# A decoder layer with experts: six turnings of the normed x on VectorE instead of TensorE, and the turning of x at another place

## The chip, the cores and the metric

The kernel runs on one core of a Trainium2 chip. What is measured is the device time of one execution in microseconds (us). The core's engines are TensorE (PE in the profile, with its weight loads as PEld), VectorE (DVE), ScalarE (ACT), GpSimd (POOL) and SyncE (SP). Each has its own instruction stream, runs it in order, and waits for the others by semaphores. SyncE and GpSimd issue the transfers of this kernel (DMA).

## What is computed

The reference is one layer of a decoder over 1024 tokens of width 1024, in float32:

```python
u = rms_norm(x, mix_norm_w)
b_gate, c_gate, h, q, k, v = split(u @ w_in)            # 512, 512, 512, 512, 128, 128 columns
y_conv = b_gate * causal_conv3(c_gate * h, conv_w)
q, k = rms_norm per head of 64 (8 heads of q, 2 of k)
y_attn = sliding_window_attention(q, k, v, sinks)        # window 128, ALiBi, a sink per head
x = x + concat(rms_norm(y_conv), rms_norm(y_attn)) @ w_out
xn = rms_norm(x, ffn_norm_w)
x = x + moe_ffn(xn)   # 64 experts of width 256, 8 per token out of 4 of 8 groups, one shared expert
```

## The kernel before

The tokens are cut into eight tiles of 128. Each engine's stream is written out by hand, with a function `step(T, N, NN, B)` that the helper `front` calls for T = 0 to 6. In one step the tile T gets its attention and its output projection, N = T+1 its input projection, convolution and the norm of q and k, NN = T+2 has its x loaded and turned, and B = T-1 gets its residual sum x1, its second norm xn and its routing. NN is missing for T = 6, B for T = 0; the step T = 0 is called `first`. The last two tiles are called TB and TL; what is left of them after the front (TL's attention, TB's and TL's routing) is a stretch of its own, where the shared expert fills in on PE. Then the routed experts follow, in jobs of two half tiles of 64 tokens.

PE needs the tokens along the free dimension, so three things are turned in each tile: x (into `uT`), the concatenated y (into `yT`) and xn (into `xnT`). `yT` and `xnT` are the same buffer. There are two ways in the kernel:

- On PE: eight 128x128 transposes with the identity into the PSUM tile `psT`, and a copy out of PSUM. y goes this way (`t_y`, L834; DVE's `read_yT`, L1524, which multiplies by the norms' weights), and xn (`t_xn`, L850; ACT's `read_xn`, L1196).
- On DVE: x of the tiles 1 to 7 goes this way (`turn_x`, L1409): sixteen transposes, each of 32 partitions by 256 elements in blocks of 32x32, in two halves of eight instructions. x's column k*128+p lies in uT at [p, k], so that an instruction reads 32 neighbouring columns in a block. `scale_uT` (L1417) then multiplies uT by the norm's weight. In the routed stage `turn_rows` (L1680) turns gathered rows of xn, and `turn_h` (L1701) the experts' hidden values.

xn's column p*8+k goes to xnT at [p, k]: the router's weights and the experts' lie in that order. `router` reads xnT on PE, and SyncE stores it to DRAM (`store_xnT`) for the shared expert. GpSimd stores xn itself (`store`), from which the routed stage gathers.

PE's order in a step is: input projection of N, group 0; `scores(T)`; group 1; `t_xn(B)`; group 2; `t_p` (L808, the softmax's p turned); a part of group 3; `p_v`; `router(B)`; the rest of group 3 and half of group 4; `t_y(T)`; the rest of group 4; `out_project(T, 0)`; `t_qk(N)`; `position(B)`; `out_project(T, 1)`. All matrix products are recorded at the helper's line L759.

DVE's order is: residual sum `x1_add(B)` (L1536), mean for xn's norm (L1360) and `xn_scale(B)` (L1549); the first half of `turn_x(NN)`; the softmax `soft_a(T)` (L1483, reads the scores) and `soft_b(T)` (L1493 to L1498); the second half of `turn_x(NN)`; `u_mul(N)` (L1422, C*h); `conv(N)` (L1429 to L1436); `o_norm(T)` (L1504 to L1511); the mean of y_attn; `route(B)` (L1564 to L1591); `read_yT(T)`; `qk_norm(N)` (L1456 to L1473); `x_rms(NN)` (L1360); `read_pos(B)` (L1597); `scale_uT(NN)`; `conv_gate(N)` (L1444); `slots(B)` (L1608 to L1621); the mean of y_conv (L1360). In the step T = 0 all of `turn_x` stands behind `u_mul`.

Between `u_mul` and `conv` the product u = C*h goes to DRAM and comes back shifted by one and two rows (`shift_u` on SyncE: one store, two loads). SyncE's queue in a step is: the load of x for NN (waits until N's x is turned and squared), the load of the residual for T (waits until B's x1 is stored), `shift_u(N)`, `store_xnT(B)`. ACT's order is: the square of x1, group 0 of N out of PSUM (L1143), the exponentials (L1156, L1158), group 1, `read_xn(B)`, group 2, `read_p` (L1170), the square of y_attn (L1183), the sigmoid (L1201), the scaling of y_attn (L1187), groups 3 and 4, the square of x of NN (L1120), q and k (L1149, L1150), and the square and the scaling of y_conv.

Of the kernel before, what the change touches and what calls it, by code (L numbers as in the profile page):

```python
# [20 lines left out]
P = 128  # L21
# [13 lines left out]
def hymba_moe(nc, x, mix_norm_w, w_in, conv_w, q_norm_w, k_norm_w, sinks, conv_out_norm_w, attn_out_norm_w,  # L35
# [15 lines left out]
    NT = S // P  # L51
    KT = D // P
# [3 lines left out]
    QUAD = 32  # L56
# [15 lines left out]
    with ExitStack() as ctx:  # L72
# [3 lines left out]
        def sem(name):  # L76
            return ctx.enter_context(nc.semaphore(name))
# [45 lines left out]
        def cut(words):  # L123
            at[0] += words
            assert at[0] <= AREA
            return area[:, at[0] - words:at[0]]
# [5 lines left out]
        xn = cut(D)  # L132
# [105 lines left out]
        s_txn = sem("txn")  # L238
# [24 lines left out]
        s_yT_ready = sem("yT_ready")  # L263
# [6 lines left out]
        s_xn_ready = sem("xn_ready")  # L270
        s_xnT_ready = sem("xnT_ready")
# [61 lines left out]
        TB, TL = tiles[-2:]  # L333
# [423 lines left out]
        def _(pe):  # L757
# [10 lines left out]
            def project(T, g, ks=range(KT)):  # L768

                _, c0, n = GROUPS[g]  # L770
                bank = (NGR * T.t + g) % 2
                if 0 in ks:
                    if g == 0:
                        pe.wait_ge(s_uT_ready, T.t + 1)
                    if T.t or g >= 2:
                        pe.wait_ge(s_proj_out, T.t * NGR + (g - 1))
                for k in ks:
                    i = mm(psP[:, bank, 0:n], uT[T.par][:, k, :], w_in_sb[:, k, c0:c0 + n], k == 0, k == KT - 1)
                if KT - 1 in ks:
                    i.then_inc(s_proj, 1)  # L780
# [45 lines left out]
            def t_y(T):  # L826
                pe.wait_ge(s_yc_scaled, T.t + 1)
                pe.wait_ge(s_ya_scaled, T.t + 1)
                if T.t:
                    pe.wait_ge(s_xnT_ready, T.t)  # L830
                else:
                    pe.wait_ge(s_uT_ready, 1)
                for k in range(KT):
                    i = nc.tensor.transpose(psT[:, k, :], ys[:, k * P:(k + 1) * P], ident[:, :])  # L834
                i.then_inc(s_ty, 1)
# [11 lines left out]
            def t_xn(T):  # L847
                pe.wait_ge(s_xn_ready, (T.t + 1) * 3)
                for k in range(KT):
                    i = nc.tensor.transpose(psT[:, k, :], xn.rearrange("t (p k) -> t k p", k=KT)[:, k], ident[:, :])  # L850
                i.then_inc(s_txn, 1)
# [14 lines left out]
            def step(T, N, NN, B):  # L866
                first = B is None
                if N:
                    project(N, 0, range(0, 6 if first else KT))
                if first:  # L870
                    t_qk(T)
                    project(N, 0, range(6, KT))
                    pe.wait_ge(s_qkT, 2)
                    project(N, 1)
                scores(T)
                if first:
                    project(N, 2)
                    project(N, 3, range(0, 3))
                elif N:
                    project(N, 1)  # L880
                if B:
                    t_xn(B)
                if B and N:
                    project(N, 2)
                t_p(T, first)
                if B and N:
                    project(N, 3, range(0, 3))
                if first:
                    project(N, 3, range(3, 5))
                p_v(T, first)  # L890
                if B:
                    router(B)
                if N:
                    project(N, 3, range(5 if first else 3, KT))
                    project(N, 4, range(0, 4))
                t_y(T)
                if N:
                    project(N, 4, range(4, KT))
                if first:
                    pe.wait_ge(s_wout_ld, 16)  # L900
                out_project(T, 0)
                if N:
                    t_qk(N)
                if B:
                    position(B)
                out_project(T, 1)
# [159 lines left out]
            for n, (j0, c) in enumerate(((0, 0), (0, 1), (HB, 0))):  # L1066
                i = nc.tensor.transpose(psW[:, 1, n * P:(n + 1) * P], tabT[:, j0:j0 + P, c], ident[:, :])
# [47 lines left out]
        def _(act):  # L1115
# [73 lines left out]
            def x1_square(T):  # L1189
                act.wait_ge(s_x1_ready, T.t + 1)  # L1190
                A(junk[:, :], residual(T), ACT.Square, accum_out=st_n[:, 0:1]).then_inc(s_x1_sq, 1)

            def read_xn(T):
                act.wait_ge(s_txn, T.t + 1)
                act.wait_ge(s_outproj, T.t + 1)
                A(xnT, psT[:, :, :], ACT.Copy).then_inc(s_xnT_ready, 1)  # L1196

# [5 lines left out]
            def step(T, N, NN, B):  # L1203
                first = B is None
                if B:
                    x1_square(B)
                if N:
                    read_group(N, 0)
                if first:
                    y_conv_square(T)  # L1210
                    y_conv_scale(T)
                    read_group(N, 1)
                exps(T, first)
                if B and N:
                    read_group(N, 1)
                if B:
                    read_xn(B)
                if N:
                    read_group(N, 2)
                read_p(T, first)  # L1220
                y_attn_square(T)
                if B:
                    sigmoid(B)
                y_attn_scale(T)
                if N:
                    read_group(N, 3)
                    read_group(N, 4)
                if NN:
                    x_square(NN)
                if N:  # L1230
                    read_qk(N)
                    y_conv_square(N)
                    y_conv_scale(N)
# [121 lines left out]
        def _(dve):  # L1355
            V = nc.vector
# [43 lines left out]
            def turn_x(T, part=range(P // QUAD)):  # L1400

                if 0 in part:
                    dve.wait_ge(s_x_ld, (T.t + 1) * 16)
                    if T.t >= 2:
                        dve.wait_ge(s_proj, (T.t - 1) * NGR)
                for a in part:
                    rows = x_in[a * QUAD:(a + 1) * QUAD].rearrange("t (k p) -> t k p", k=KT)
                    for q in range(P // QUAD):
                        i = V.transpose(uT[T.par][q * QUAD:(q + 1) * QUAD, :, a * QUAD:(a + 1) * QUAD],  # L1409
                                        rows[:, :, q * QUAD:(q + 1) * QUAD])  # L1410
                if P // QUAD - 1 in part:
                    i.then_inc(s_tx, 1)
# [126 lines left out]
            def xn_rms(T):  # L1539

                dve.wait_ge(s_x1_sq, T.t + 1)
                if T.t:
                    dve.wait_ge(s_txn, T.t)
                    dve.wait_ge(s_xn_st, T.t * 32)
                mean_eps(st_n[:, 1:2], st_n[:, 0:1], D, s_xn_ready)

            def xn_scale(T):
                dve.wait_ge(s_xn_ready, T.t * 3 + 2)
                V.scalar_tensor_tensor(out=xn, in0=residual(T), scalar=st_n[:, 2:3], in1=ffnw[:, :], op0=ALU.mult,  # L1549
                                       op1=ALU.mult).then_inc(s_xn_ready, 1)  # L1550

            def route(T):

# [70 lines left out]
            def step(T, N, NN, B):  # L1624
                first = B is None
                if B:
                    x1_add(B)
                    xn_rms(B)
                    xn_scale(B)
                if NN and not first:  # L1630
                    turn_x(NN, range(0, 2))
                soft_a(T, first)
                soft_b(T, first)
                if NN and not first:
                    turn_x(NN, range(2, 4))
                if N:
                    u_mul(N)
                    if first:
                        turn_x(NN)
                    conv(N)  # L1640
                o_norm(T)
                y_attn_rms(T)
                if B:
                    route(B)
                read_yT(T)
                if N:
                    qk_norm(N)
                if NN:
                    x_rms(NN)
                if B:  # L1650
                    read_pos(B)
                if NN:
                    scale_uT(NN)
                if N:
                    conv_gate(N)
                if B:
                    slots(B)
                if N:
                    y_conv_rms(N)
# [115 lines left out]
            h_mul(2, side(2), one_col[:, 0:1], 2)  # L1775
            read_shared(0, side(0))

            dve.wait_ge(s_txn, NT)
            dve.wait_ge(x1_st[0], 8 * NT)
            dve.wait_ge(x1_st[1], 8 * NT)  # L1780
            dve.wait_ge(s_post_pe, 1)
# [94 lines left out]
            t = NLATE - 1  # L1876
# [34 lines left out]
```

## Time and profile before

| | |
|---|---|
| time, median of three runs | 1382.61 us (1382.29 to 1383.82) |
| the profiled execution's own time | 1382.61 us |
| its span, first to last instruction | 1379.5 us |
| PE busy | 1356.1 us (98%) |
| DVE busy | 989.6 us (72%) |
| ACT busy | 690.1 us (50%) |
| GpSimd busy | 564.0 us (41%) |
| granted clock of PE, mean | 0.998 |

The span runs from the first to the last instruction of the profiled execution; its time has 3.1 us around it. Busy time counts an engine's own work, not its waits. The granted clock is given as a share of full speed.

### The profile page before, as it was taken

To read this page: it belongs to the slowest core of one execution; us is meant where nothing else is said; L and a number is where in the kernel's file an instruction comes from. 1 tells how busy PE (TensorE), PEld (TensorE's weight loads), DVE (VectorE), ACT (ScalarE), POOL (GpSimd) and SP (SyncE) were. 2 spreads that over 40 slices of the span, in tenths; PEclk is the share of its full clock that TensorE was granted. 3 is DMA by queue.
4 is the path that set the end of the run, shared out by engine and by line. 5 is a ranking of instruction groups with operands and counts; after the bars stand their busy time and mean duration, and the time that the engine had idled before them with its cause. 6 is when DMAs were issued, how large, how long until landed. Compare 5 with 4: busy or idle time off the path is not lost.

```text
span 1379.5 us, 23980 instructions
## 1 busy us (share of the span) xinstructions
PE 1356.1 (98%) x5843; PEld 578.4 (42%) x5844; DVE 989.6 (72%) x2355; ACT 690.1 (50%) x646; POOL 564.0 (41%) x713
## 2 busy tenths in 40 slices
PE   7999999999999999999999999999999999999998
PEld 3456465564655543333333333333333333333333
DVE  2655655556535468988888888888888888888852
ACT  1223323333243313666666666666666666666640
POOL 3020303213131353555555555555555555555521
PEclk9999999999999999999999999999999999999999
DMA  9522212112027447999999999998999999999937
GB/s 341 215 79 77 62 54 85 46 54 70 30 85 322 175 133 275 345 350 320 313 373 366 329 322 347 298 278 265 348 317 370 375 344 321 335 324 301 370 47 216
DMA packets 77039, 333.75 MB, mean 242 GB/s; under 512 B 16119, under 2 KB 17656, under 8 KB 51332
## 3 DMA queue, kind: packets, MB, share of 16 engines
q1 hardware_dynamic: 46148, 253.29, 47.4%
q0 software_dynamic: 30848, 79.94, 23.4%
q8 instruction: 21, 0.34, 0.1%
q14 instruction: 22, 0.18, 0.0%
HBM read 286.41 MB, written 65.11 MB: 255 GB/s over the span
## 4 chain that ended last, share of the span: by engine, by line
PE 95%; DMA 2%; issue 1%; POOL 1%; DVE 1%; ACT 0%; ACTq 0%; SPq 0%; POOLq 0%; DVEq 0%
PE psP L759 59%; PE psW L759 33%; DMA wts<-in_w_in_dram 1%; PE psW L808 1%; PE psT L834 1%; PE psT L850 1%; POOL slot_table L640 0%; PE psW L785 0%; DMA area<-xn_dram,rows_i 0%; DMA tabT<-slot_table,jobrow_i 0%; DVE bias L1680 0%; DMA slot_table<-pay,slot_i 0%; POOL st_q L571 0%; ACT wts L1272 0%; ACT area L1196 0%
## 5 line engine op out<-in xcount | busy, mean ns | idle before, releaser
L759 PE MATMUL psP<-wts,bias 128*64 (+1 forms) x1296 | 571.7, 594 | 3.6 <-DVE bias L1680 3.6
L759 PE MATMUL psP<-area,bias 128*64 128x512 f32 x1264 | 557.1, 594 | 0.0
L759 PE MATMUL psW<-wts,area 128*64 (+2 forms) x1592 | 427.0, 593 | 1.4 <-ACT wts L1272 0.9
L1680 DVE STREAM_TRANSPOSE bias<-area 64x512 f32<-64x512 f32 x316 | 352.1, 1114 | 6.8 <-DMA area<-xn_dram,rows_i 1.2
L759 PEld LDWEIGHTS psP<-wts,bias 128*64 128x64 f32 (+1 forms) x1296 | 179.2, 139 | 366.0 <-issue 366.0
L1701 DVE STREAM_TRANSPOSE area<-dsq 32x64 f32<-32x64 f32 x1264 | 298.4, 236 | 22.4
L759 PE MATMUL psP<-wts,area 128*128 128x512 f32 (+1 forms) x704 | 287.7, 560 | 6.9 <-DMA wts<-in_w_in_dram 4.8
L1279 ACT ACTIVATE area<-wts 128x4096 f32 x77 | 278.6, 3618 | 13.3 <-issue 5.5
L759 PEld LDWEIGHTS psW<-wts,area 128*64 128x64 f32 (+1 forms) x1592 | 153.2, 147 | 246.9 <-issue 245.3
L1262 ACT ACTIVATE area<-psW 128x1024 f32<-128x1024 f32 x79 | 80.9, 1025 | 230.5 <-PE psW L759 165.6
L690 POOL DMA_INDIRECT area<-xn_dram,gidx x150 | 156.1, 1041 | 93.0 <-POOL gidx L686 65.3
L759 PEld LDWEIGHTS psP<-wts,area 128*128 128x128 f32 x704 | 131.1, 191 | 137.9 <-issue 128.1
L714 POOL DMA_INDIRECT out_dram<-area,sidx x79 | 117.3, 1485 | 157.1 <-ACT area L1262 130.8
L759 PEld LDWEIGHTS psP<-area,bias 128*64 128x64 f32 x1264 | 173.4, 137 | 0.0
L1272 ACT ACTIVATE wts<-wts 128x2048 f32 x79 | 150.9, 1911 | 36.0 <-issue 33.3
L714 POOL DMA_INDIRECT x_dram<-area,sidx x79 | 112.5, 1424 | 27.3 <-issue 24.6
L1691 DVE SCALAR_TENSOR_TENSOR dsq<-dsq,area,psP 128x256 f32<-128x256 f32 x79 | 52.9, 669 | 83.8 <-ACT dsq L1246 83.7
L571 POOL TENSOR_TENSOR st_y<-st_y,minus_half 128x1 f32<-128x1 f32 x16 | 8.9, 557 | 174.5 <-DVE st_y L1360 174.5
L1143 ACT ACTIVATE area<-psP,st_x 128x512 f32<-128x512 f32 x32 | 21.8, 683 | 108.3 <-PE psP L759 101.9
L640 POOL DMA_INDIRECT slot_table<-pay,slot_i x64 | 62.5, 977 | 20.1 <-issue 19.1
L686 POOL COPY gidx<-rows_i 128x2 int32 x75 | 14.4, 191 | 116.1 <-DVE bias L1680 116.0
L571 POOL TENSOR_TENSOR st_q<-st_q,minus_half 128x10 f32<-128x10 f32 x8 | 15.7, 1967 | 106.1 <-DVE st_q L1360 106.1
(227 smaller groups left out, 796.7 us busy)
## 6 DMA issues: line engine op xcount, KB each, us to landing
wts<-in_w_exp_gate_dram SPq DMA_DIRECT2D x64, 1024.0 KB, 9.3
wts<-in_w_exp_up_dram SPq DMA_DIRECT2D x64, 1024.0 KB, 13.0
wts<-in_w_exp_down_dram SPq DMA_DIRECT2D x64, 1024.0 KB, 8.0
wts<-in_w_in_dram SPq DMA_DIRECT2D x4, 2048.0 KB, 17.9
area<-in_x_dram SPq DMA_DIRECT2D x15, 512.0 KB, 3.6
wts<-in_w_out_dram SPq DMA_DIRECT2D x1, 4096.0 KB, 18.3
area<-u_dram SPq DMA_DIRECT2D x16, 256.0 KB, 3.0
xn_dram<-area POOLq DMA_DIRECT2D x16, 256.0 KB, 2.8
```

What stands on the lines that cost most here:

```text
L571: nc.gpsimd.tensor_tensor(out_, in_, minus_half[:, 0:n], ALU.pow).then_inc(sem_, 1)
L640: pool.indirect_dma_start(out=table[:, :], out_offset=bass.IndirectOffsetOnAxis(ap=slot_i[:, n:n + 1], axis=0), in_=pay[:, t, j, :], in_of ...
L690: pool.indirect_dma_start(out=xg[:, par, g], out_offset=None, in_=xn_halves, in_offset=bass.IndirectOffsetOnAxis(ap=gidx[:, 2 * par + g:2 ...
L714: pool.indirect_dma_start(out=(out2, x1_dram)[b][:, :], out_offset=bass.IndirectOffsetOnAxis(ap=sidx[b][:, par:par + 1], axis=0), in_=ysb[ ...
L759: return nc.tensor.matmul(out_, lhsT, rhs, start=start, stop=stop)
L1143: A(dst, psP[:, bank, 0:n], ACT.Copy, scale=st_x[:, 2:3]).then_inc(s_proj_out, 1)
L1262: A(ysb[:, par], psW[:, 2:4, :].rearrange("p a n -> p (a n)"), ACT.Copy).then_inc(s_y_ready, 1)
L1272: A(dn_b, wts[:, bass.ds((e % NSLOT) * SLOTW + 2 * GUW, FT * D)], ACT.Copy).then_inc(s_dn_copy, 1)
L1279: A(gu_b[par].rearrange("p m k f -> p (m k f)"), wts[:, bass.ds((e % NSLOT) * SLOTW, 2 * GUW)], ACT.Copy) \
L1680: i = V.transpose(xT[par][u * HB:(u + 1) * HB, :, b * HB:(b + 1) * HB] .rearrange("p k (g t) -> p g k t", g=2), rows[:, u])
L1691: V.scalar_tensor_tensor(out=hh.rearrange("t (f p) -> t p f", f=FT), in0=sg.rearrange("t (p f) -> t p f", f=FT), scalar=w, in1=psP[:, par, ...
L1701: i = V.transpose(hT[1 - par][q * QUAD:(q + 1) * QUAD, :, t * QUAD:(t + 1) * QUAD], hh[t * QUAD:(t + 1) * QUAD].rearrange("t (f q p) -> t ...
```

## The change

For the tiles 0 to 5 xn is turned on DVE, by a new function `turn_xn` with sixteen transposes in two halves. They stand where the two halves of `turn_x` stood: ahead of the softmax and behind it. PE's `t_xn` and ACT's `read_xn` leave the front's steps; they stay for TB and TL, and their counts are renumbered. `turn_x` goes to two other places: its first half between `u_mul` and `conv`, its second half behind `qk_norm` and ahead of `x_rms`. PE's wait ahead of `t_y` for a free `psT` now asks for the last `read_yT`, except in TL; and the mean for xn's norm waits for xn turned by DVE, except in TL.

```diff
             def t_y(T):
                 pe.wait_ge(s_yc_scaled, T.t + 1)
                 pe.wait_ge(s_ya_scaled, T.t + 1)
-                if T.t:
+                if T is TL:
                     pe.wait_ge(s_xnT_ready, T.t)
+                elif T.t:
+                    pe.wait_ge(s_yT_ready, T.t)
                 else:
                     pe.wait_ge(s_uT_ready, 1)
...
                     project(N, 1)
-                if B:
-                    t_xn(B)
                 if B and N:
                     project(N, 2)
...
             def read_xn(T):
-                act.wait_ge(s_txn, T.t + 1)
+                act.wait_ge(s_txn, T.t - TB.t + 1)
...
                     read_group(N, 1)
-                if B:
-                    read_xn(B)
                 if N:
                     read_group(N, 2)
...
                 if T.t:
-                    dve.wait_ge(s_txn, T.t)
+                    if T is TL:
+                        dve.wait_ge(s_txn, 1)
+                    else:
+                        dve.wait_ge(s_xnT_ready, T.t)
                     dve.wait_ge(s_xn_st, T.t * 32)
...
+            def turn_xn(T, part):
+                if 0 in part:
+                    dve.wait_ge(s_xn_ready, T.t * 3 + 3)
+                for a in part:
+                    rows = xn[a * QUAD:(a + 1) * QUAD].rearrange("t (p k) -> t k p", k=KT)
+                    for q in range(P // QUAD):
+                        i = V.transpose(xnT[q * QUAD:(q + 1) * QUAD, :, a * QUAD:(a + 1) * QUAD],
+                                        rows[:, :, q * QUAD:(q + 1) * QUAD])
+                if P // QUAD - 1 in part:
+                    i.then_inc(s_xnT_ready, 1)
...
                     xn_scale(B)
-                if NN and not first:
-                    turn_x(NN, range(0, 2))
+                    turn_xn(B, range(0, 2))
                 soft_a(T, first)
                 soft_b(T, first)
-                if NN and not first:
-                    turn_x(NN, range(2, 4))
+                if B:
+                    turn_xn(B, range(2, 4))
                 if N:
                     u_mul(N)
-                    if first:
-                        turn_x(NN)
+                    if NN:
+                        turn_x(NN, range(0, 4 if first else 2))
                     conv(N)
                 o_norm(T)
...
                 if N:
                     qk_norm(N)
+                if NN and not first:
+                    turn_x(NN, range(2, 4))
                 if NN:
                     x_rms(NN)
...
-            dve.wait_ge(s_txn, NT)
+            dve.wait_ge(s_txn, 2)
```

## Rows read from the trace of the kernel before

**Rows 1.** The page: span, busy time by engine, chain by engine, loads of x (last column: us to landing).

```profile
span 1379.5 us, 23980 instructions
...
PE 1356.1 (98%) x5843; PEld 578.4 (42%) x5844; DVE 989.6 (72%) x2355; ACT 690.1 (50%) x646; POOL 564.0 (41%) x713
...
PE 95%; DMA 2%; issue 1%; POOL 1%; DVE 1%; ACT 0%; ACTq 0%; SPq 0%; POOLq 0%; DVEq 0%
...
area<-in_x_dram SPq DMA_DIRECT2D x15, 512.0 KB, 3.6
```

**Rows 2.** Windows of one front step and the routed stage: us, busy by engine, PEclk, DMA.

```profile
202.30:258.70 56.40, 56.40 (x236) 32.46 (x235) 32.53 (x78) 18.73 (x39) 14.12 (x16) 1.00 0.19 61
...
520.00:1379.00 859.00, 851.46 (x3886) 297.18 (x3886) 712.41 (x1669) 534.47 (x320) 432.74 (x548) 1.00 0.93 314
```

**Rows 3.** Chain that ended last, three stretches of the front: start us, us, what.

```profile
112.48 0.89 PE psT L850 x8
...
209.41 6.87 PE psP L759 x16
...
225.32 0.89 PE psT L850 x8
226.21 6.87 PE psP L759 x16
233.08 1.75 PE psW L808 x16
...
251.38 6.87 PE psW L759 x16
...
394.59 0.88 PE psT L850 x8
```

**Rows 4.** DVE's three kinds of transpose by line: ns min/median/max, first and last start.

```profile
L1409 DVE STREAM_TRANSPOSE area<-area x112: 425/436/442, 36.3 to 339.5; 32x256 f32<-32x256 f32 x112
...
L1680 DVE STREAM_TRANSPOSE bias<-area x316: 1085/1114/1136, 515.1 to 1320.6; 64x512 f32<-64x512 f32 x158
...
L1701 DVE STREAM_TRANSPOSE area<-dsq x1264: 222/236/243, 533.3 to 1337.1; 32x64 f32<-32x64 f32 x181
```

**Rows 5.** DVE in order of time, one step: start us, us, what, [idle before <- releaser].

```profile
200.74 0.15 DVE L1360 TENSOR_SCALAR st_x<-st_x 128x1 f32<-128x1 f32 x1
202.49 0.22 DVE L1597 SCALAR_TENSOR_TENSOR mr<-psW,m_all 128x64 f32<-128x64 f32 x1 [1.61 <-PE psW L759]
...
206.75 0.14 DVE L1360 TENSOR_SCALAR st_y<-st_y 128x1 f32<-128x1 f32 x1
209.44 1.23 DVE L1536 TENSOR_TENSOR area<-psW,area 128x1024 f32<-128x1024 f32 x1 [2.55 <-PE psW L759]
...
212.70 1.29 DVE L1549 SCALAR_TENSOR_TENSOR area<-area,st_n,ffnw 128x1024 f32<-128x1024 f32 x1 [0.67 <-POOL st_n L571]
...
218.30 2.29 DVE L1483 SCALAR_TENSOR_TENSOR area<-psW,bias 128x2048 f32<-128x2048 f32 x1 [0.83 <-PE psW L759]
...
223.48 3.59 DVE L1409 STREAM_TRANSPOSE area<-area 32x256 f32<-32x256 f32 x8
228.23 0.69 DVE L1422 TENSOR_TENSOR area<-area 128x512 f32<-128x512 f32 x1 [1.16 <-ACT area L1143]
234.52 0.69 DVE L1429 TENSOR_TENSOR area<-area,convw 128x512 f32<-128x512 f32 x1 [5.60 <-DMA area<-u_dram]
...
241.01 0.69 DVE L1511 TENSOR_TENSOR area<-psW,st_s 128x512 f32<-128x512 f32 x1 [2.71 <-PE psW L759]
...
249.69 1.23 DVE L1524 TENSOR_TENSOR area<-psT,outw 128x1024 f32<-128x1024 f32 x1 [0.67 <-PE psT L834]
```

**Rows 6.** ACT in order of time, same step.

```profile
227.43 0.19 ACT L1158 ACTIVATE st_s<-st_s 128x8 f32<-128x8 f32 x1
...
228.10 1.00 ACT L1196 ACTIVATE area<-psT 128x1024 f32<-128x1024 f32 x1
```

**Rows 7.** SyncE's DMA issues in order of time, same step: the load of x.

```profile
253.09 0.33 SPq L396 DMA_DIRECT2D area<-in_x_dram  x1
```

## The prediction

> **What bounds the kernel now.** I read the page first: TensorE (PE) is busy for 1356.1 of 1379.5 us, and the chain that ended last is 95% PE [rows 1]. The windows by stage then say where this holds: in one step of the front, 202.3 to 258.7, PE is busy for all 56.40 us, VectorE (DVE) for 32.53 and ScalarE (ACT) for 18.73, with PE's granted clock at 1.00; from 520 us on, the routed experts, PE has 851.46 of 859 [rows 2]. So a microsecond taken out of PE's stream is a microsecond of the kernel, as long as nothing that PE waits for comes late. The chain in order of time shows PE's pieces back to back, the eight transposes of the normed x (L850) among them, once in each step [rows 3]. The list of one step on DVE shows in brackets how long DVE stood idle before an instruction, and for whom; this is the cover that the added work has [rows 5].
>
> **What is removed.** The front's steps T = 1 to 6 each lose the eight PE transposes of tile B = T-1. In the chain each such piece takes 0.87 to 0.89 us: the first of six begins at 112.48 and takes 0.89, the last at 394.59 and takes 0.88 [rows 3]. 6 x 0.88 = 5.3 us. The tiles 6 and 7 keep theirs. ACT loses one copy of 1.00 us a step (L1196, 228.10) [rows 6]; ACT is busy for a third of the step, and nothing that bounds the end waits for it there, so I count nothing. PE's wait ahead of the transposes of y now asks for the yT of the step before, long done: nothing.
>
> **What is added: sixteen DVE transposes of 32x256 a tile.** The trace has two neighbours. The turning of x (L1409), same shape, reads its 32 columns side by side: 436 ns. The turning of gathered rows (L1680), 64x512, reads columns eight words apart, and the new one does the same ("t (p k) -> t k p", k = 8): 1114 ns [rows 4]. The bounds are therefore 436 and, as if half the partitions and columns saved nothing, 1114. Between them: 32x256 at 436 and 32x64 at 236 give 200/192 = 1.04 ns an element and 169 ns of fixed cost; L1680 then pays (1114-169)/512 = 1.85 ns an element, and the new instruction 169 + 256 x 1.85 = 642 ns. I take 642, since the read pattern is L1680's: 5.14 us for a half of eight, 10.3 a tile, where the half of x's turning in that place took 3.59 [rows 5].
>
> The row thus shows a spread read at 1.85 ns an element against 1.04 for a dense one [rows 4]. The Trainium skill (SBUF — State Buffer, "Door 1: The DMA port swizzle") says that accesses which each go to a new 16-byte line pay a penalty, so that four fp32 words is as far as one strides for free; it gives no size. By that rule the dense price, which would make the halves as cheap as they were, is the wrong one; the sum below is the same at either.
>
> **Where this lies, step T = 3.** DVE ends the scaling of xn at 212.70 + 1.29 = 213.99. The first half's only wait is for that, the instruction ahead of it on its own engine, and it ends at 219.13; the softmax's first operation (L1483) began at 218.30, having waited 0.83 for the scores, so it is 0.83 late. The second half begins 0.83 behind 223.48 and ends at 229.45; the product C*h (L1422) began at 228.23, so it is 1.22 late [rows 5] (what it needs of ACT, behind the exponentials, moves by 0.83 alone). In general it is late by 2H - 4.31 - 4.75 = 2H - 9.06, H being the time of a half. ACT's last exponential began at 227.43 and moves to 228.3 [rows 6]; PE's transposes of p began at 233.08 [rows 3] and move to 232.2 without the 0.88: not touched.
>
> From C*h on, u goes through DRAM and back, and DVE stood 5.60 us for it, until 234.52 [rows 5]. The first half of the turning of x now stands there: 8 x 436 = 3.5 us, so it costs nothing; it leaves 2 us. The convolution begins 1.22 late. Behind it DVE stood 2.71 us for PE's p x v (until 241.01) [rows 5]; PE is 0.88 earlier, so 1.83 is left, and 1.22 fits. If it did not, next in line are the routing of B and the reading of y (L1524), which stood 0.67 for PE and ended at 249.69 + 1.23 = 250.92; the output projection that needs it began at 251.38 [rows 3, 5], which leaves 0.46. In all PE is held up once C*h is late by more than 1.83 + 0.67 + 0.46 = 2.96 us: 1.74 more than I count.
>
> The second half of x's turning moves behind the norm of q and k, in front of the next tile's x_rms (L1360, 200.74). It ends 3.5 us later, at 204.2. The reading of the positions behind x_rms had waited 1.61 for PE and began at 202.49; it now begins at 204.4, and all up to the mean of y_conv (206.75) is 1.9 late, until 208.8. The residual addition behind it stood 2.55 for PE, until 209.44: 0.6 is left [rows 5]. PE's next projection, which needs the scaled uT made before that, began at 209.41 [rows 3]: in time. So nothing.
>
> The load of the tile after waits until x is turned. SyncE issued it at 253.09 [rows 7]; it now waits until 257.2 + 3.5 = 260.7, and lands 3.6 us later [rows 1], 20 us ahead of the first half of its turning (228.23 + 56.4 = 284.6). The load of the residual that queues behind it on SyncE waits for the store of x1, which follows the next residual addition (209.44 + 56.4 = 265.8 at the earliest), and is not held. The store of xnT follows the loads of u on SyncE, which land at 235.7, 14 us before y is written over it. GpSimd's queue gets no new wait ahead of its scatters: it waits for xn scaled, which is not moved. The router needs xnT behind p x v, at about 240; it is there at 229.5.
>
> **The sum.** The profiled execution took 1382.61 us, the median of the runs, its span 1379.5 with 3.1 around it. 1382.61 - 5.3 + 0 = 1377.3 us, 0.38% less. What can be told from no change is 0.2%, 2.8 us: the runs before lie 1.5 us apart.
>
> **The rivals.** (1) DVE becomes the bound between scores and output projection. At a price of 751 ns an instruction (H = 6.01, 2.96 late) PE begins to wait; at 806 (0.88 later) the gain is gone; from 835 (0.46 a step more) the kernel is over 0.2% slower; at the upper bound of 1114, H = 8.91, C*h is 8.76 late, PE loses 5.80 - 0.88 = 4.92 us a step, and it ends at 1382.6 + 6 x 4.92 = 1412. For it: the row of 1114 itself, and that both halves lie on the one chain with little idle time. Against it: the price worked out from the same row leaves 109 ns an instruction. With PE full and DVE not, I give it 8 in 100 for slower and 5 in 100 for a part of the gain, 1379 to 1381. The Trainium skill (VectorE: DVE Perf Modes, "Rules for kernel authors") sends a 128x128 transpose to TensorE where its result may go to PSUM, and to DVE only a 32x32 one. By that rule the change goes the wrong way and this rival is the outcome; the traces so far bear it out by the row of 1114 alone.
>
> (2) The gain is given back behind the front: the routed stage has its DMA engines at a share of 0.93 [rows 2], and if the experts' weights set its pace, or the stage from 428 to 520, where gathers end the waits, then 1382.6 stays. Against it: DMA has 2% of the chain, and PE 851 of 859 us there [rows 1, 2]; the loads are released by work that moves forward with PE. 8 in 100.
>
> (3) The second half of x's turning isn't covered, because only 0.6 us is left before the residual addition. Each microsecond over it comes on top of C*h's lateness and so eats the 1.74 us that it still has; the gain is gone at 0.6 + 1.74 + 0.88 = 3.2 us more than counted, which would need 8 x 836 ns where 8 x 436 is measured for the same instruction on the same data. 3 in 100, at 1382.
>
> **How the numbers follow.** Forecast: 1377.3, chance 76 in 100, its own range 1376 to 1378.5 by the spread of the runs. Faster by over 0.2%: it and most of the partial case, 0.80; same: the given-back case, the third and the rest of the partial one, 0.12; slower: 0.08. The range 1376.0 to 1380.5 takes the forecast and half of the partial case and leaves out some 2 in 10.
>
> **What would show it.** Right: no L850 before the last two tiles, PE back to back through the front with steps of 55.5 us; new transposes at about 640 ns; idle time before the convolution near 2 us, before L1511 near 0.6, before the residual addition near 0.6; the routed stage beginning 5.3 us earlier. Wrong: transposes above 750 ns, or PE waiting for L1524 at the output projection, for the residual addition at the scores, or for scaled uT; or a routed stage that begins 5 us earlier and ends at the old time.

## The result, and the profile after

The changed kernel takes 1375.64 us (median of six, 1374.25 to 1376.36), the kernel before in the same comparison 1383.21: a ratio of 0.9947, interval 0.9936 to 0.9957. By the ratio that is 7.3 us less, where 5.3 were forecast (the two medians lie 7.6 apart), and the time is 0.4 us below the low end of the range. Side by side, by the profiled executions:

| us | before | forecast | after |
|---|---|---|---|
| time of the profiled execution | 1382.61 | 1377.3 | 1375.68 |
| its span | 1379.5 | 1374.2 | 1373.9 |
| time outside the span | 3.1 | 3.1 | 1.8 |
| front: first product of the routed stage begins | 519.90 | 514.6 | 514.53 |

So the span came out 0.3 from its forecast, and most of what is left of the miss lies outside the span.

The page after: span, busy time, an instruction queue (transfers, MB, share), chain by engine, and the group of the new transposes.

```profile
span 1373.9 us, 23968 instructions
...
PE 1351.3 (98%) x5795; PEld 573.3 (42%) x5796; DVE 1050.8 (76%) x2451; ACT 684.7 (50%) x640; POOL 569.2 (41%) x713
...
q8 instruction: 21, 0.34, 0.1%
...
PE 93%; DMA 4%; issue 1%; DVE 1%; POOL 1%; ACT 0%; SPq 0%; POOLq 0%; ACTq 0%; DVEq 0%
...
L1559 DVE STREAM_TRANSPOSE area<-area 32x256 f32<-32x256 f32 x96 | 60.7, 632 | 1.6
```

Against [rows 1] PE loses 4.8 us of busy time and 48 products (six tiles of eight), DVE gains 61.2 us, and PE keeps 98%: 60.7 us of new work on DVE went into its idle time.

The windows after, one front step and the routed stage (the columns of [rows 2]):

```profile
200.30:255.80 55.50, 55.50 (x227) 31.57 (x225) 42.55 (x95) 17.82 (x38) 15.15 (x16) 1.00 0.20 62
515.00:1373.00 858.00, 851.15 (x3886) 297.05 (x3882) 712.75 (x1669) 534.48 (x320) 432.62 (x548) 1.00 0.93 314
```

PE is full through the step at a granted clock of 1.00, as in [rows 2], and DVE's share of it has gone from 32.53 of 56.40 to 42.55 of 55.50.

The chain after, one step:

```profile
200.53 7.04 PE psW L759 x19
207.56 6.87 PE psP L759 x16
214.43 1.99 PE psW L759 x32
216.42 13.93 PE psP L759 x32
230.35 1.75 PE psW L808 x16
...
248.65 6.87 PE psW L759 x16
...
256.06 7.04 PE psW L759 x19
```

Where [rows 3] have eight transposes between two projections, the two now join in one piece of 13.93. From 200.53 to 256.06 the step is 55.53.

DVE after in order of time, the same step:

```profile
199.01 3.59 DVE L1407 STREAM_TRANSPOSE area<-area 32x256 f32<-32x256 f32 x8
202.63 0.15 DVE L1358 TENSOR_SCALAR st_x<-st_x 128x1 f32<-128x1 f32 x1
...
207.60 1.23 DVE L1534 TENSOR_TENSOR area<-psW,area 128x1024 f32<-128x1024 f32 x1 [0.51 <-PE psW L759]
...
212.18 5.14 DVE L1559 STREAM_TRANSPOSE area<-area 32x256 f32<-32x256 f32 x8
217.34 2.29 DVE L1481 SCALAR_TENSOR_TENSOR area<-psW,bias 128x2048 f32<-128x2048 f32 x1
...
222.46 5.17 DVE L1559 STREAM_TRANSPOSE area<-area 32x256 f32<-32x256 f32 x8
227.66 0.69 DVE L1420 TENSOR_TENSOR area<-area 128x512 f32<-128x512 f32 x1
228.27 3.57 DVE L1407 STREAM_TRANSPOSE area<-area 32x256 f32<-32x256 f32 x8
233.87 0.69 DVE L1427 TENSOR_TENSOR area<-area,convw 128x512 f32<-128x512 f32 x1 [2.03 <-DMA area<-u_dram]
...
238.28 0.69 DVE L1509 TENSOR_TENSOR area<-psW,st_s 128x512 f32<-128x512 f32 x1 [0.62 <-PE psW L759]
...
246.96 1.23 DVE L1522 TENSOR_TENSOR area<-psT,outw 128x1024 f32<-128x1024 f32 x1 [0.68 <-PE psT L836]
```

The brackets are to be read against [rows 5]: the wait for the scores ahead of the softmax (0.83) is gone, the one for u has gone from 5.60 to 2.03, the one for p x v from 2.71 to 0.62, the one for the residual addition from 2.55 to 0.51. None of these places sends a wait to PE: from 80 to 420 us PE has no wait in either profile.

### The profile page after: what moved, and what is told of

It reads as the page before. It is cut to its first block, busy times and chain, and to the rows that moved or that the text cites. A ratio compares the mean times of both kernels' runs of the same rounds, so it can differ in the third digit from the quotient of the medians.

```text
span 1373.9 us, 23968 instructions
## 1 busy us (share of the span) xinstructions
PE 1351.3 (98%) x5795; PEld 573.3 (42%) x5796; DVE 1050.8 (76%) x2451; ACT 684.7 (50%) x640; POOL 569.2 (41%) x713
## 4 chain that ended last, share of the span: by engine, by line
PE 93%; DMA 4%; issue 1%; DVE 1%; POOL 1%; ACT 0%; SPq 0%; POOLq 0%; ACTq 0%; DVEq 0%
PE psP L759 59%; PE psW L759 32%; DMA area<-x_dram 2%; PE psW L808 1%; DMA wts<-in_w_in_dram 1%; DMA x_dram<-area,sidx 1%; PE psT L836 1%; POOL slot_table L640 0%; PE psW L785 0%; DMA area<-xn_dram,rows_i 0%; DMA tabT<-slot_table,jobrow_i 0%; DVE bias L1693 0%; DMA slot_table<-pay,slot_i 0%; POOL st_q L571 0%; PE psT L852 0%
## 5 line engine op out<-in xcount | busy, mean ns | idle before, releaser
L640 POOL DMA_INDIRECT slot_table<-pay,slot_i x64 | 62.5, 977 | 20.1 <-issue 19.1
L1559 DVE STREAM_TRANSPOSE area<-area 32x256 f32<-32x256 f32 x96 | 60.7, 632 | 1.6
```

What stands on the lines that cost most here:

```text
L640: pool.indirect_dma_start(out=table[:, :], out_offset=bass.IndirectOffsetOnAxis(ap=slot_i[:, n:n + 1], axis=0), in_=pay[:, t, j, :], in_of ...
L1559: i = V.transpose(xnT[q * QUAD:(q + 1) * QUAD, :, a * QUAD:(a + 1) * QUAD], rows[:, :, q * QUAD:(q + 1) * QUAD])
```

## Where the gain over the forecast lies

**Ahead of the routed stage** nothing: it begins 519.90 - 514.53 = 5.37 us earlier, as forecast.

**Behind the routed loop** PE pauses with nothing waited for that the profile shows. The pause lies where PE leaves the conditional branch with the last jobs (`end_of_jobs`) and goes on with the late shared expert (`gate_up_late`). PE in order of time, before:

```profile
1344.98 4.55 PE L759 MATMUL psP<-wts,area 128*128 128x512 f32 x10 [2.10 <-issue]
```

and after:

```profile
1338.82 4.56 PE L759 MATMUL psP<-wts,area 128*128 128x512 f32 x10 [1.27 <-issue]
```

The pause is 0.83 shorter, so these products begin 6.16 earlier.

**At the very end** most of that is lost again. DVE in order of time, before:

```profile
1374.01 0.69 DVE L1880 TENSOR_TENSOR area<-area 128x512 f32<-128x512 f32 x1 [2.11 <-DMA area<-x_dram]
1375.07 0.69 DVE L1883 TENSOR_TENSOR area<-psW,area 128x512 f32<-128x512 f32 x1 [0.37 <-PE psW L759]
```

and after:

```profile
1368.81 0.69 DVE L1893 TENSOR_TENSOR area<-area 128x512 f32<-128x512 f32 x1 [3.06 <-DMA area<-x_dram]
1369.54 0.69 DVE L1896 TENSOR_TENSOR area<-psW,area 128x512 f32<-128x512 f32 x1
```

The last sums need a load of x1 and PE's product. Before, the load came first and DVE stood 0.37 for PE. After, PE's product is there and the load is what ended the wait; the second sum comes only 5.53 earlier. This is why the chain of the page after has 4% DMA: it ends with that load. 5.37 + 0.83 - 0.63 = 5.57, and the spans differ by 1379.5 - 1373.9 = 5.6.

**Outside the span** 3.1 became 1.8. One execution says little here, so I take means over all executions of each kernel, in the runs of all experiments too: before (92 executions) 1382.54 with a span of 1379.92, after (11) 1375.70 with 1373.93. The time is 6.84 less, 6.00 in the span and 0.84 outside it. Before, the time outside is 1.97 to 2.32 in 52 of 92 and 2.79 to 5.36 in the other 40; after, it is 1.73 to 1.82 in all 11. So before has a base some 0.25 higher and a tail that after has not. The pause and the tail outside the span are what the paddings and the last experiment are about.

## The experiments

Times are means over the executions of a run; "outside" is time less span.

**The two kernels again.** Whether the result and the split above come back.

> The kernel before, unchanged, timed against itself, to see the time that lies around the span in many executions. Theory A (the forecast's sum is right and the rest is outside the span): its executions show a time about 3 us above their span, in some or all of them, where the changed kernel had 1.8. Theory B (the second gain lies within the span and the profiled execution of before happened to be a short one): time less span is 1.8 us as in the changed kernel, and the spans of before reach 1381 us and more. Ratio 1.000.

> The changed kernel again, beside the kernel before on one chip. Both theories: 7 us faster if the first measurement stands, 5.3 us (0.9962) if it was the draw of the runs. Span 1373.9, time less span 1.8 us.

Before again: 1382.65 (ratio 1.0001, 0.9992 to 1.0010), pause 2.0, outside 1.99 to 4.05, in 7 of 11 at least 2.79. After again: 1376.06 (0.9953, 0.9939 to 0.9966), routed stage from 514.75, pause 0.7, outside 1.73 to 1.82. The gain and the split stand.

**Only the turning of x moves; xn stays on PE.**

```diff
-                if NN and not first:
-                    turn_x(NN, range(0, 2))
                 soft_a(T, first)
                 soft_b(T, first)
-                if NN and not first:
-                    turn_x(NN, range(2, 4))
...
-                    if first:
-                        turn_x(NN)
+                    if NN:
+                        turn_x(NN, range(0, 4 if first else 2))
...
+                if NN and not first:
+                    turn_x(NN, range(2, 4))
```

> Only the turning of x is moved to its two new places; xn stays on PE and ACT, and DVE's two old places stay empty. By the sum: PE's stream isn't touched, no wait of PE comes late, 0 us within 1.5 (1382 to 1384), span 1379.5, and the softmax begins where it did, on the scores. Rival (the move itself carries the gain above 5.3 us, since the transfers of x fall at another time): 1.5 to 2 us faster.

1382.43, ratio 1.0000 (0.9991 to 1.0009). DVE in order of time:

```profile
209.40 1.23 DVE L1536 TENSOR_TENSOR area<-psW,area 128x1024 f32<-128x1024 f32 x1 [0.50 <-PE psW L759]
...
218.26 2.29 DVE L1483 SCALAR_TENSOR_TENSOR area<-psW,bias 128x2048 f32<-128x2048 f32 x1 [4.32 <-PE psW L759]
...
228.15 0.69 DVE L1422 TENSOR_TENSOR area<-area 128x512 f32<-128x512 f32 x1 [4.78 <-ACT area L1143]
```

The move alone costs nothing and gains nothing. It opens two gaps of 4.32 and 4.78 in the chain of the softmax, and the two halves of xn's turning are what fills them. The residual addition keeps 0.50, so the third rival has no cost to show.

**Only xn goes to DVE; the halves of x stay where they were,** so that each place of the softmax's chain holds two halves. The edit is against the changed kernel.

```diff
+                if NN and not first:
+                    turn_x(NN, range(0, 2))
                 soft_a(T, first)
                 soft_b(T, first)
                 if B:
                     turn_xn(B, range(2, 4))
+                if NN and not first:
+                    turn_x(NN, range(2, 4))
...
-                    if NN:
-                        turn_x(NN, range(0, 4 if first else 2))
+                    if first:
+                        turn_x(NN)
...
-                if NN and not first:
-                    turn_x(NN, range(2, 4))
```

> xn is turned on DVE as in the change, but x's halves stay in their old places, so that both halves of both stand ahead of and behind the softmax. By the forecast's formula the product C*h is late by 2H - 9.06 with H = 5.14 + 3.57 = 8.71: 8.4 us, of which 2.96 are covered: PE loses 5.4 - 0.88 = 4.5 us in each of the five steps that have both turnings, and gains 0.88 in the sixth: 22 us slower than before, 1404. Rival (what bounds DVE's work is its sum of busy time and not the place, 42.8 of 55.5 us): 1376 as with the whole change. Theory L: time less span 1.8, since PE's stream is the changed kernel's.

1408.85 (1404.74 to 1410.73, four executions), ratio 1.0206 (1.0190 to 1.0221): 26.3 us slower than before, where 22 were expected, and 33 slower than after with the same instructions on every engine. DVE in order of time, and then PE's waits from 80 to 440 (total, times, longest):

```profile
232.56 2.29 DVE L1481 SCALAR_TENSOR_TENSOR area<-psW,bias 128x2048 f32<-128x2048 f32 x1
...
246.51 0.69 DVE L1420 TENSOR_TENSOR area<-area 128x512 f32<-128x512 f32 x1
253.79 0.69 DVE L1427 TENSOR_TENSOR area<-area,convw 128x512 f32<-128x512 f32 x1 [6.59 <-DMA area<-u_dram]
```

```profile
PE psT L836 <- issue: 14.0, 5, 3.5
PE psW L759 <- DVE area L1522: 5.6, 5, 1.2
```

This is the first rival: C*h is late, the round trip of u through DRAM behind it is not covered by anything, and PE waits 19.6 us at the transposes of y and at the output projection. The wait at the transposes, which the profile puts down to issue, ends with ACT: in the same step ACT had stood 12.58 for DVE's L1509, behind the convolution, and its scaling of y_attn ended at 261.20, PE's transposes beginning at 261.30. The profiled span is 1403.0, 29.1 longer than after; what the waits don't explain goes with PE's clock, whose mean is 0.992 against 0.998, by estimate 8.4 us of 1403. The other three executions have spans of 1407.9 to 1408.9; where they lost 5 us more no trace shows. The windows around the wait of 3.5 us that ends at 261.30 (the columns of [rows 2], PEclk third from the end):

```profile
255.00:261.20 6.20, 2.80 (x11) 1.71 (x9) 3.71 (x12) 2.83 (x6) 0.57 (x1) 0.99 0.00 1
261.30:263.00 1.70, 1.70 (x8) 1.70 (x9) 1.53 (x12) 0.48 (x1) 0.00 (x0) 0.50 0.00 0
263.00:266.00 3.00, 2.63 (x10) 1.88 (x8) 2.47 (x13) 0.26 (x1) 0.00 (x0) 0.76 0.00 0
```

Behind the wait the granted clock is 0.50, the 1.2 GHz level, and eight transposes of y take 1.94 in the order of time, where after has 1.04.

**PE's transposes of xn four times over,** on the kernel before (24 more a step, results unused): what does one cost in place?

```diff
-            def t_xn(T):
+            def t_xn(T, times=1):
...
-                for k in range(KT):
+                for k in list(range(KT)) * times:
...
-                    t_xn(B)
+                    t_xn(B, 4)
```

> The kernel before with PE's eight transposes of the normed x done four times over in each of the six front steps (same data, same place, 24 more transposes a step). By the sum: 6 x 3 x 0.88 = 15.8 us slower, 1398.5 to 1399. Rival (the time answers to PE's stream by more than its length, as 7.3 measured against 5.3 would have it): 15.8 x 7.3/5.3 = 21.8 us slower. Should the steps have slack that hides some of it: less than 15.8.

1397.55, ratio 1.0108 (1.0092 to 1.0123). The chain:

```profile
171.46 3.57 PE psT L850 x32
...
207.61 7.04 PE psW L759 x19
...
230.56 3.57 PE psT L850 x32
...
266.72 3.60 PE psW L759 x11
```

The step is 59.11, which is 2.69 over the 56.43 of before, 0.90 for each eight; the routed stage begins at 535.89, 16.0 later. But the time is only 15.0 later, and the pause behind the loop is gone from the profile. PE's work in the front is thus worth its own time and nothing above it; the added 288 instructions of PE moved the pause too.

**Products as padding.** If the pause and the tail outside the span come from where PE's stream lies in the pieces in which it is loaded, they must follow the number of its instructions. The instruction queue that the page lists (21 transfers, 0.34 MB, before and after) moves pieces of 16 KB; that it is PE's and that a piece holds 256 instructions is an assumption by which the paddings were chosen. The pages bear out the first half: the queue has 22 transfers in the four kernels with the most products on PE (5923 to 5987), and 21 in all the others (5795 to 5859), those with 96 more instructions on DVE among them. The change takes 96 out (48 products and their weight loads). Each padding product (128x64 in bfloat16, ahead of the front, result unused) adds two.

```diff
+            pe.wait_ge(s_const_pool, 7)
+            for _ in range(48):
+                mm(psW[:, 3, 0:64], ones_bf[:, :], ones_bf[:, 0:64], True, True)
```

After with 48, which is before's place:

> The changed kernel with 48 short bf16 products (64 columns, into a PSUM bank that nothing holds yet, results unused) ahead of the front, so that PE's stream is as long as before by count: 48 transposes left, 48 products are back. Theory L (the time outside the span hangs on where PE's stream ends, so on its length): time less span rises from a steady 1.8 us to 2.0 to 4.1, as before the change, and the time by 1 us beyond the products' own 1.5 us or so. Rival (it hangs on something else of the change, DVE's or ACT's stream, or the transfers): time less span stays at 1.8.

Before with 80, which is after's place (160 more, or 96 less and a piece):

> The kernel before with 80 such products. PE's instructions come in pieces of 16384 bytes by the trace's instruction queue; if an instruction has 64 bytes and a product two of them, 80 more products on top of the 48 transposes that the change leaves out make 256 instructions, one piece: PE's stream then ends at the same place within a piece as the changed kernel's. Theory L: time less span falls to a steady 1.8 us, while the span grows by the products' own 2 to 3 us. Rival: it stays at 2.0 to 4.1.

After with 176, before's place and a piece:

> The changed kernel with 176 short products ahead of the front: 48 that stand for the transposes left out, and 128 more, which would be one whole piece of PE's instructions (256 of 64 bytes). Theory L: about half of the executions show 3 us and more outside the span, as before the change and as with 48 products (2 of 6), and none in the changed kernel or before with 80. Rival (chance, or the length alone and not its place in a piece): 1.8 throughout. Span longer by the products' own 3 to 5 us.

Before with 16, the place of the kernel with four times the transposes:

> The kernel before with 16 short products ahead of the front: 32 more PE instructions. The kernel with fourfold transposes had 288 more, which is 32 more than a whole piece of 256; its profile has no pause of PE behind the loop of the routed jobs, and its executions have 2.8 to 4.0 us outside the span. If both hang on the place in a piece: no pause here, a span 1 to 2 us shorter than before in spite of the products (1378), and 2.8 us or more outside it. Rival (the pause hangs on something else of the change, on DVE's or ACT's stream): a pause of 2.0 to 2.2 as before, span 1380.

After with 128, its own place and a piece:

> The changed kernel with 128 short products ahead of the front, 256 PE instructions or one whole piece. If pause and end hang on the place in a piece: a pause of 0.7 to 1.4 us and a steady 1.8 us outside the span, as in the changed kernel, with the products' own 3 us or so in the span. Rival (they hang on the length): a pause of another size, and executions with 2.8 us and more outside the span, as with 176 products (3 of 11).

| kernel | place | pause | outside | of it 2.79 or more | span, mean | time | ratio to before |
|---|---|---|---|---|---|---|---|
| before | before | 2.1, 2.0 | 1.97 to 5.36 | 40 of 92 | 1379.92 | 1382.54 | |
| after + 48 | before | 1.8 | 1.77 to 3.03 | 2 of 6 | 1374.80 | 1377.02 | 0.9965 (0.9953 to 0.9977) |
| after + 176 | before | 2.0 | 1.81 to 3.16 | 3 of 11 | 1378.54 | 1380.77 | 0.9991 (0.9982 to 1.0000) |
| after | after | 1.3, 0.7 | 1.73 to 1.82 | 0 of 11 | 1373.93 | 1375.70 | 0.9947 (0.9936 to 0.9957) |
| after + 128 | after | 1.2 | 1.73 to 1.82 | 0 of 7 | 1376.64 | 1378.40 | 0.9969 (0.9958 to 0.9980) |
| before + 80 | after | 1.4 | 1.96 to 2.07 | 0 of 11 | 1380.98 | 1382.99 | 1.0006 (0.9997 to 1.0015) |
| before + 16 | before + 32 | none | 2.06 to 3.63 | 7 of 11 | 1378.06 | 1380.98 | 0.9990 (0.9981 to 0.9999) |
| four times the transposes | before + 32 | none | 2.82 to 3.96 | 5 of 5 | 1394.42 | 1397.55 | 1.0108 (1.0092 to 1.0123) |

The padding itself delays the front (the routed stage begins at 514.84 with 48, 517.59 with 128, 518.59 with 176; before, 521.88 with 80, 520.04 with 16), so spans are compared less that. Pause and tail go with the place and not with the transposes: with the change and before's place both come back, and without the change and at after's place the pause is short and no tail is seen. A shift in time instead of a shift in place is ruled out by the kernels that leave PE's count alone. With after's count (xn alone, two or four extra DVE transposes, ACT's copies) the pause is 1.0 to 1.3 and none of 23 executions has a tail, though the routed stage of these kernels begins 0.2 to 30 us later than after's. With before's count (x moved, 96 more on DVE) it is 2.0 and 2.2, with a tail in 6 of 22. The pauses come from one profile a run, and after's two differ by 0.6, so that they carry less than the tail. Take off the padding's own delay, and the two kernels differ by 5.3 us where both lie at after's place (1382.99 - 1.98 against 1375.70) and by 5.8 at before's (1382.54 against 1377.02 - 0.31): the rest of the 6.8 is the place.

The traces show what lies at these places. The records of the instruction queue have a piece of 16 KB that begins 1.7 to 2.4 us behind the span's last instruction in the four profiled executions with 2.8 or more outside (3.11 before, 3.03 with 48, 3.23 with 16, 2.82 with four times the transposes), and in none of the twelve others (1.73 to 2.28). At the pause they have two pieces near each other: in the 14 profiles with a pause the first begins 0.9 to 1.6 us before PE stops, in the two without one 11.4 us before. So pause and tail go with when PE's own instructions are fetched; that PE stands still for them is the likely reading, and no experiment separates it from another.

With 16 products more, before is 1.86 shorter in span, for PE in order of time has no bracket behind the loop:

```profile
1342.74 4.56 PE L759 MATMUL psP<-wts,area 128*128 128x512 f32 x10
```

That kernel also shows that the place doesn't repeat after 128 instructions, since its 32 and the 160 of the one with 80 would then be the same place.

**Extra DVE transposes ahead of C*h** (copies of the last one, into a buffer not in use): how much cover is left?

```diff
...
+                for e in range(extra):
+                    i = V.transpose(tabR[e * QUAD:(e + 1) * QUAD].rearrange("p g (k n) -> p (g k) n", n=QUAD),
+                                    rows[:, :, q * QUAD:(q + 1) * QUAD])
...
-                    turn_xn(B, range(2, 4))
+                    turn_xn(B, range(2, 4), 4)
```

> The changed kernel with four more DVE transposes of the same kind (into a buffer that is not in use, results unused) behind the second half of xn's, ahead of C*h. By the formula C*h is 1.22 + 4 x 0.642 = 3.79 us late; 2.96 are covered, PE loses 0.83 us a step: 5 us slower than the changed kernel, 1381, and the wait shows at the output projection for the reading of y. Rival (the cover is larger than worked out): no change, 1376.

> The changed kernel with two more DVE transposes of the same kind ahead of C*h. By the forecast's formula C*h is 1.22 + 2 x 0.642 = 2.50 us late, under the cover of 2.96: no change, 1375.7, span 1374. If the cover is 2.5 or less, as the four more transposes left it (they cost 1.2 us a step where 0.83 were expected): at most 1 us over six steps.

With two: 1375.87, as after; PE has no wait in the front. With four: 1384.16, ratio 1.0011 (1.0002 to 1.0021), 8.5 more than after where 5 were expected. The chain with four:

```profile
195.49 7.13 PE psW L759 x16
...
203.17 7.05 PE psW L759 x19
210.25 1.24 DVE area L1534
...
232.86 0.70 DVE area L1420
...
250.92 1.22 DVE area L1522
252.19 2.84 PE psW L759 x6
```

The step is 252.19 - 195.49 = 56.70, 1.17 over after's. From 203.17 to the output projection at 252.19 it is 0.90 more than after's 48.12, and the piece behind the wait takes 7.13 instead of 6.87, the other 0.26. C*h begins 22.6 behind the end of the output projection there (210.22), 18.8 before [rows 3, 5], 20.1 after: it is 3.8 late and costs 0.9, so the cover is 2.9. Six such steps make 7.0; the routed stage begins 7.9 later (522.45), and the 0.9 between I did not trace.

**Is the 0.25 of base outside the span due to ACT's or DVE's stream?** The change takes six copies out of ACT's, with their waits, and puts 96 transposes into DVE's. Six small copies on ACT were put into after, and 96 small transposes on DVE (under its wait for u) into before; their results are unused.

```diff
+                if B:
+                    A(tabR[:, 0, :], ident[:, :], ACT.Copy)
```

> The changed kernel with one small ACT copy a step (128x128, into a buffer not in use) where the copy of xn stood, so that ACT's stream has as many copies as before. Time less span is 1.73 to 1.82 us in the changed kernel and never under 1.96 in the one before, with PE's stream padded or not. If this 0.2 us hangs on ACT's stream: 1.96 to 2.1 here. Rival (on DVE's, or on something else): 1.8 as in the changed kernel. Span 1374.

```diff
+                    if B:
+                        for d in range(16):
+                            V.transpose(tabR[(d % 4) * QUAD:(d % 4 + 1) * QUAD, d // 8, (d // 4) % 2 * 64:(d // 4) % 2 * 64 + 64],
+                                        ident[0:QUAD, 0:64])
```

> The kernel before with sixteen small DVE transposes (32x64, into a buffer not in use) in each of the six steps, under the wait for u ahead of the convolution, so that DVE's stream is as long as the changed kernel's; 16 x 0.24 = 3.8 us in a wait of 5.6. By the sum: time as before, span 1379.8. If the 0.2 us outside the span hangs on DVE's stream: the least time less span is 1.8 here. Rival: 1.96 to 2.0. By theory L the executions with 3 us and more stay, since PE's stream is that of before.

After with ACT's copies: 1375.88, outside 1.73 to 1.82, no change, so it is not ACT's copies. Before with DVE's transposes: 1381.92, ratio 0.9995 (0.9986 to 1.0004), a pause of 2.2, and outside 1.75 to 1.80 in five of 11, 2.01 to 2.09 in four, 3.0 and 3.06 in two. The low base of after appears in a kernel without the change, but not always: DVE's stream seems to have a part in it, and this is not settled.

## What was right in the prediction, and where its sum failed

**What is removed** was right: 5.37 us by the start of the routed stage, 5.3 forecast, and PE's four-fold transposes cost 0.90 each eight.

**The price of a DVE transpose** was right: 632 ns measured, 642 forecast, from L1680's slope and the fixed cost of two dense shapes [rows 4]. After's turning of x still takes 436. The Trainium skill (SBUF — State Buffer, "Door 1: The DMA port swizzle") says that accesses which each go to a new 16-byte line pay a penalty. The trace agrees, 632 against 436 for the same 32x256.

**The places** were right. Idle time before the convolution, before the p x v reading and before the residual addition: 2, 0.6 and 0.6 forecast, 2.03, 0.62 and 0.51 measured. C*h 1.22 late: 1.3 measured (20.10 behind the start of the next projection, 227.66 - 207.56, against 228.23 - 209.41 = 18.82). The cover of 2.96: 2.9 by the kernel with four extra transposes. The load of x waits as forecast, until 258.16 (260.7 less three steps of 0.88 is 258.1):

```profile
258.16 0.33 SPq L396 DMA_DIRECT2D area<-in_x_dram  x1
```

**The rivals.** The first is a real mechanism: the kernels with xn alone and with four extra transposes show it, and its point of decision lies about where it was put, 1.6 us beyond the change against 1.74. Behind that point its price was set too low: 22 and 5 us expected of the two kernels, 26.3 and 8.5 measured. It didn't come because the price was 632 and because x had left its places. The Trainium skill (VectorE: DVE Perf Modes, "Rules for kernel authors") sends a 128x128 transpose to TensorE where its result may go to PSUM. Here the measurement goes the other way, 5.4 us less in a front where PE has no idle time and DVE 42% of it (56.40 - 32.53 of 56.40) [rows 2]. The second and third rivals didn't happen: the routed stage begins and ends earlier, and the residual addition keeps 0.51.

**The step that failed** is the sum's "its span 1379.5 with 3.1 around it. 1382.61 - 5.3 + 0 = 1377.3". It carries over the 3.1 and everything behind the front as constants. The span alone was right (1374.2 forecast, 1373.9 measured; 6.00 less by the means, of which 0.6 is beyond the front's 5.37). The 3.1 was not a constant: in the kernel before it varies from 1.97 to 5.36 between executions, mean 2.62, and it is 1.78 after. The experiments tie its tail, and the pause behind the loop, to the number of instructions in PE's stream: 96 less moves them to another place, and a padding that puts the place back brings them back. This is a side effect of the change; another count could have taken it the other way. The terms, by means where there are several executions: front 5.4, the rest of the span 0.6 (the pause is 0.8 to 1.4 shorter, of which the load of x1 at the end takes a part back), outside 0.84; together 6.8. At equal places 5.3 to 5.8 are left, so the forecast had the worth of the change itself nearly right, and what came on top is the luck of the count. The range failed with it: its low end held the spread of the runs but no term for what lies outside the span.

**Left open:** whether PE stands still for the fetch itself (that pause and tail follow the place, and that a fetch lies beside them, is shown), why only some executions at before's place have the tail, and the base of 0.25.

## What to carry to other kernels

Moving work from a full engine to a half-idle one pays if each piece finds a place in a chain that has idle time of its own: here x had to leave the softmax's chain first, and the same transposes without that move made the kernel 2% slower. Read the lateness at each waiting place against the idle time in brackets and stop short of the point where the full engine waits, for a wait costs its length and, here, a slower clock behind it. Where an effect is some tenths of a per cent, compare span and time apart and over several executions: 32 instructions more on one engine left the kernel before 1.6 us faster by the means, at the edge of the noise (ratio 0.9990, 0.9981 to 0.9999).

## What the runs showed of the hardware that was not expected

- PE's pause behind the routed loop, with nothing waited for, is 0 to 2.2 us, and the time outside the span 1.7 to 5.4 us. Both go with the place of PE's stream: at before's place 51 of 131 executions have 2.79 or more outside the span, at after's place none of 52, and 32 instructions beyond before's place 12 of 16 (over all the kernels of this study that lie there).
- A transfer of 16 KB of instructions behind the last instruction of the span goes with the long time outside it, in 4 of 4 profiled executions with 2.8 us or more, and in none of 12 with 2.3 or less.
- After a wait of 3.5 us PE's granted clock was 0.50, and its next eight transposes took 1.94 us instead of 1.04.
- Two extra transposes of DVE a step cost nothing and four cost 8.5 us: the price of lateness is zero up to the cover, and behind it more than the lateness itself, by 0.26 a step in PE's piece that follows the wait.
